# A decoder layer on eight cores: own-token products unsplit and channel-major, whole-sequence tiles first

## What was changed

The order of the weight stream puts the whole-sequence tiles earlier and moves q, C, uq, uk and z between them; the out blocks of the state (out8 to out15) come before those of attention (out0 to out7). Only the 13 whole-sequence blocks are still split; q, C, z and out are unsplit float32, with the weights as the stationary operand, two halves of 64 channels, and the window's 66 tokens moving, so that channels lie on partitions. Attention's values, the state's output and the norms are channel-major too. The squares are added by VectorE and then by a product with ones. The FFN's norm factor is applied to the result of the up product (`up_scaled`). The down product of a chunk comes two chunks after its up product, between the halves of that one, where it came after one's own. The position part of the scores is split. A block is issued once the block three before it has landed and its place is free; the blocks after the first 12 behind xs7 have 37 places (35 before). Places that working tensors use are handed over in groups, each behind a semaphore.

```diff
-    [("kd", KD * 80, True), ("kv0", D, True)]
-    + [(f"q{i}", 2 * R_Q, True) for i in range(4)]
-    + [("kv1", D, True)]
-    + [("B0", D, True), ("B1", D, True)]
-    + [("C0", D, True), ("C1", D, True)]
-    + [(f"uq{i}", min(2, 9 - 2 * i) * BANK, False) for i in range(5)]
-    + [(f"uk{i}", 4 * R_KV, False) for i in range(2)]
-    + [(f"z{k}", D, True) for k in range(KD)]
-    + [(f"uv{i}", 4 * KKV * DV, False) for i in range(2)]
-    + [(f"xs{m}", D, True) for m in range(XT)]
-    + [(f"out{k}", D, True) for k in range(2 * KD)]
-    + [(name, D, False) for c in range(UPC + 1)
-       for name in [f"up{4 * c + i}" for i in range(4) if c < UPC] + [f"dn{2 * c - 2 + i}" for i in range(2) if c]]
+    [("kd", KD * 80, True), ("kv0", D, True), ("kv1", D, True), ("B0", D, True), ("B1", D, True)]
+    + [(f"q{i}", 2 * R_Q, False) for i in range(4)]
+    + [("C0", D, False), ("C1", D, False), ("uq0", 2 * BANK, False), ("xs0", D, True)]
+    + [(f"uq{i}", min(2, 9 - 2 * i) * BANK, False) for i in range(1, 5)]
+    + [("uk0", 4 * R_KV, False), ("xs1", D, True), ("uk1", 4 * R_KV, False), ("xs2", D, True)]
+    + [b for m in range(3, 7) for b in ((f"z{2 * m - 6}", D, False), (f"xs{m}", D, True), (f"z{2 * m - 5}", D, False))]
+    + [("xs7", D, True), ("uv0", 4 * KKV * DV, False)]
+    + [(f"out{k}", D, False) for k in range(KD, KD + 4)]
+    + [("uv1", 4 * KKV * DV, False)]
+    + [(f"out{k}", D, False) for k in [*range(KD + 4, 2 * KD), *range(KD)]]
+    + [(name, D, False) for c in range(UPC + 2)
+       for name in ([f"up{4 * c}", f"up{4 * c + 1}"] if c < UPC else []) + ([f"dn{2 * c - 4}"] if c >= 2 else [])
+       + ([f"up{4 * c + 2}", f"up{4 * c + 3}"] if c < UPC else []) + ([f"dn{2 * c - 3}"] if c >= 2 else [])]
 )
 AT = {name: i for i, (name, _, _) in enumerate(STREAM)}
 SPLITS = [name for name, _, split in STREAM if split]
 SPLIT_AT = {name: j for j, name in enumerate(SPLITS)}
-SLOTS = 9
-PARTS = 7
-EXTRA = 8
-X_HOMES = 4
-MORE = 7
-HOMES = SLOTS + EXTRA + X_HOMES + MORE + PARTS
-FFN = AT["up0"]
-X2_BANKS = (6, 7)
-UP_BANKS = (4, 5, 2, 3)
+PARTS = 3
+RING = 12
...
+ORDER = (
+    [PART_AT + (len(SPLITS) - PARTS + x) % PARTS for x in range(PARTS)]
+    + [WEIGHED_AT, WEIGHED_AT + 1]
+    + [STATE_AT + x for x in range(4)]
+    + [KEYS_AT + x for x in range(6)]
+    + [LATE % RING]
+    + [TOKENS_AT + x for x in range(2)]
+    + [X_AT + x for x in range(8)]
+    + [(LATE + x) % RING for x in range(1, RING)]
+)
+QUEUED = 3
+X_CUTS = ((0, 1), (1, 2), (2, 4), (4, 6), (6, 8))
+UP_BANKS = (0, 1, 2, 3)
...
+            def load(name):
+                i = AT[name]
+                h = home_at(i)
+                if i >= QUEUED:
+                    sp.wait_ge(*landed(STREAM[i - QUEUED][0]))
+                if held(h, i):
+                    sp.wait_ge(s_used, held(h, i)[-1] + 1)
+                sp.dma_start(home[h][:, 0:STREAM[i][1]], weights[name]).then_inc(s_land[i % (QUEUED + 1)], 16)
...
+            late = [name for name, _, _ in STREAM[LATE:]]
+            for x in range(PARTS):
+                sp.wait_ge(*used(SPLITS[len(SPLITS) - PARTS + x]))
+                load(late[x])
 
             sp.wait_ge(s_st, XT // 2)
-            for i in range(FFN + 9, FFN + 15):
-                load(i)
-            sp.dma_start(gain_b[:, :], gains[0:1, :].broadcast_to([WIN, D])).then_inc(s_gain, 16)
+            for name in late[3:5]:
+                load(name)
+
+            sp.wait_ge(s_y, 1)
+            for name in late[5:9]:
+                load(name)
+
+            sp.wait_ge(s_S, RT)
+            for name in late[9:16]:
+                load(name)
+
+            sp.wait_ge(s_ol, 2)
+            for name in late[16:18]:
+                load(name)
+
+            sp.wait_ge(*used("uv1"))
+            for name in late[18:26]:
+                load(name)
+            sp.wait_ge(s_kvt, KKV)
             for h in range(2):
                 sp.dma_start(gain_l[h * OWN:(h + 1) * OWN, :],
                              gains[1:2, h * BANK:(h + 1) * BANK].broadcast_to([OWN, BANK])).then_inc(s_gain, 16)
-            for i in range(AT["out13"], FFN):
-                load(i)
-
-            sp.wait_ge(s_ydiag, GROUPS)
-            for i in range(FFN + 15, FFN + 17):
-                load(i)
-            sp.wait_ge(s_yn, GROUPS)
-            for i in range(FFN + 17, len(STREAM)):
-                load(i)
-            for h in range(2):
-                sp.wait_ge(s_y, h + 1)
-                sp.dma_start(y_t[:, h * BANK:(h + 1) * BANK], y_out[h * OWN:(h + 1) * OWN, :]).then_inc(s_out, 16)
+            for name in late[26:]:
...
+            def mix_gains(dst, gain):
+                step(ve.tensor_tensor(wide(dst).rearrange("p a (m q) -> p a m q", q=WIN),
+                                      pair(3).rearrange("p a (m q) -> p a m q", q=WIN),
+                                      gain.rearrange("p (a m) -> p a m", a=2).unsqueeze(3)
+                                      .broadcast_to([P, 2, KD // 2, WIN]), ALU.mult))
+
+            mix_gains(mix_gf, gain_cf[:, :])
+            mix_gains(mix_g, gain_c[:, :])
+            dve.wait_ge(s_rp, 1)
+            dve.wait_ge(s_xw, 2)
+            done()
             for half in range(2):
-                cols = slice(half * BANK, (half + 1) * BANK)
-
-                dve.wait_ge(s_mixsq, half + 1)
-                step(ve.tensor_tensor(mix_n[:, cols], ps[0:WIN, 2 + half, :], gain_b[:, cols], ALU.mult))
-                if half == 0:
-                    bias_of(col(ST_TAIL + 2, WIN), col(ST_TAIL, WIN), s_mixsq, s_mixb)
-            dve.wait_ge(s_rpost, 1)
+                t = slice(4 * half, 4 * half + 4)
+                step(ve.tensor_tensor(mix_gf[:, t, :], mix_gf[:, t, :], over(rstd_p[:, :], 4), ALU.mult))
+                done()
+                ve.tensor_tensor(x2[:, t, :], mix_gf[:, t, :], xwf[:, t, :], ALU.add).then_inc(s_x2, 1)
...
+            def up_scaled(b):
+                dve.wait_ge(*used(f"up{4 * b + 3}"))
+                if b >= 2:
+                    dve.wait_ge(s_fconv, b - 1)
+                ve.tensor_tensor(u32[b % 2][:, :, :], ps[:, UP_BANKS[b % 4], 0:4 * WIN].rearrange("p (i q) -> p i q", q=WIN),
+                                 over(rstd_f[:, :], 4), ALU.mult).then_inc(s_u, 1)
...
+            def channels(bank, col0, w, moving, first, last, n=WIN):
+                for h in range(2):
+                    ins = mm(ps[h * HP:(h + 1) * HP, bank, col0:col0 + n], w[:, h * HP:(h + 1) * HP], moving, start=first,
+                             stop=last, skip_group_check=True)
+                return ins
...
-            def rows_by(outs, x_hi, x_lo, hi, lo, cols, first, last):
-
-                for out, w in zip(outs, cols):
-                    mm(out, x_hi, hi[:, w], start=first, stop=False)
-                    mm(out, x_lo, hi[:, w], start=False, stop=False)
-                    ins = mm(out, x_hi, lo[:, w], start=False, stop=last)
-                return ins
...
+            def z_block(k):
+                pe.wait_ge(*landed(f"z{k}"))
+                w = block_of(f"z{k}")
+                for m in range(XT):
+                    ins = channels(6 + m // 4, m % 4 * WIN, w[:, m * P:(m + 1) * P], xwn[:, k, CWIN - WIN:],
+                                   k == 0 and m % 4 == 0, k == KD - 1)
+                ins.then_inc(s_used, 1)
...
+            for m in range(3, XT):
+                pe.wait_ge(s_evac, TILE[f"xs{m - 2}"] + 1)
+                tile(f"xs{m}", FRONT)
+                if m == 3:
+                    pe.wait_ge(s_csx, 2)
+                    pe.wait_ge(s_seg2, 2)
+                if m < XT - 1:
+                    z_block(2 * m - 6)
+                if m % 2:
+                    past_state((m - 3) // 2)
+                tile(f"xs{m}", BACK)
+                if m < XT - 1:
+                    z_block(2 * m - 5)
+                turn_values(m - 1)
...
+                    mm(out, qpe_hi[:, q], kpe_hi[:, c0:c1], start=False, stop=False)
+                    mm(out, qpe_hi[:, q], kpe_lo[:, c0:c1], start=False, stop=False)
+                    mm(out, qpe_lo[:, q], kpe_hi[:, c0:c1], start=False, stop=False)
...
+            pe.wait_ge(s_yn, 1)
+            for k in range(KD, 2 * KD):
+                if k == KD + 2:
+                    pe.wait_ge(s_plo, 2 * RT)
+                    latent_values(1)
+                if k == KD + 4:
+                    head_values(1)
+                pe.wait_ge(*landed(f"out{k}"))
+                out_block(k, range(KD), gz[:, k - KD, :]).then_inc(s_used, 1)
+            pe.wait_ge(s_attsum, 1)
+            mm(ps[:, 5, 2 * WIN:3 * WIN], ones[:, :], sum_a[:, :], start=True, stop=True, skip_group_check=True)\
+                .then_inc(s_attss, 1)
+            pe.wait_ge(s_attn, 1)
+            for k in range(KD - 2):
+                pe.wait_ge(*landed(f"out{k}"))
+                out_block(k, range(KD), att_n[:, k, :]).then_inc(s_used, 1)
...
-            for c in range(UPC + 1):
-                if c < UPC:
```

(214 more changed lines are left out.)

1696 lines of the change are left out of this document (772 added, 924 removed).

## The program it belongs to

```python
def reference(...):
    h = jnp.concatenate([meta, x], axis=1)
    for l in range(DEPTH):
        hn = rms_norm(h, norm_mix_pre[l])
        q_c, kv_c, k_pe, z, xbc, dt_raw = split_cols(hn @ w_in[l], IN_SPLITS)   # 384, 256, 64, 1024, 1536, 16
        attn = mla_group(q_c, kv_c, k_pe, ...)          # 8 heads, 128 + 64 query/key, 128 value channels
        ssm = ssd_group(z, xbc, dt_raw, ...)            # 16 heads of 64, state 128, conv of width 4, gate silu(z)
        mix = jnp.concatenate([rms_norm(attn, attn_out_norm[l]), ssm], axis=-1) @ w_out[l]
        h = h + rms_norm(mix, norm_mix_post[l])
        hn = rms_norm(h, norm_ffn_pre[l])
        h = h + rms_norm(conv_ffn(hn, w_up[l], ffn_conv_w[l], ffn_conv_b[l], w_down[l]), norm_ffn_post[l])
    return h[:, N_META:]

def conv_ffn(h, w_up, conv_w, conv_b, w_down):          # w_up 1024 x 5632, w_down 2816 x 1024
    u = causal_dwconv(h @ w_up, conv_w, conv_b)
    g, v = jnp.split(u, 2, axis=-1)
    return (jax.nn.silu(g) * v) @ w_down
```

## Baseline

| | before |
|---|---|
| runs | 360.88, 360.94, 369.32 us, median 360.94 us |
| profiled execution, core 3: span | 361.2 us |
| the eight cores' spans | 342.4 to 361.2 us |
| TensorE busy | 288.3 us (80%), 2901 matmuls |
| VectorE busy | 184.5 us (51%) |
| ScalarE busy | 124.7 us (35%) |
| DMA | 64.44 MB read, 179 GB/s over the span |
| mean granted TensorE clock, core 3 | 0.895 |
| 0 to 220 us: TensorE busy | 190.9 us |
| 220 to 330 us: TensorE busy, DMA | 78.3 us, 292 GB/s |

### Profiler output for the unedited kernel

How to read it: one execution, slowest core, us unless ns; L and a number is a source line. 1 busy time by engine, 2 the same in 40 slices (tenths; PEclk the granted TensorE clock), 3 DMA queues, 4 the chain that set the end, 5 groups by cost and what they waited for, 6 DMA issues and landing times.

```text
span 361.2 us, 6792 instructions; the slowest of 8 cores (342.4 to 361.2 us)
## 1 busy us (share of the span) xinstructions
PE 288.3 (80%) x2901; PEld 235.2 (65%) x2901; DVE 184.5 (51%) x343; ACT 124.7 (35%) x244; POOL 7.1 (2%) x27
## 2 busy tenths in 40 slices
PE   0974999999999999999579959553977677777774
PEld 0863889656666799999579736231866556666662
DVE  2765494396675655788587856043142222113232
ACT  3741642654525744421132338033131111111122
POOL 7000000000000000000000000000000000000000
PEclk9996999896599999999969998958599888889898
DMA  7993722485153514007802699999999999910001
GB/s 160 256 341 108 232 43 75 147 257 152 39 167 116 176 35 141 2 1 240 284 0 61 196 313 321 285 354 326 353 327 329 310 328 328 348 52 2 4 3 29
DMA packets 19343, 65.41 MB, mean 181 GB/s; under 512 B 2281, under 2 KB 2475, under 8 KB 19313
## 3 DMA queue, kind: packets, MB, share of 16 engines
q1 hardware_dynamic: 19153, 64.71, 57.3%
q10 hardware_dynamic: 160, 0.26, 0.2%
HBM read 64.44 MB, written 0.26 MB: 179 GB/s over the span
## 4 chain that ended last, share of the span: by engine, by line
PE 32%; DMA 8%; DVE 7%; ACT 6%; issue 3%; SPq 2%; ACTq 0%; DVEq 0%
PE ps L1562 13%; PE ps L1573 8%; DMA block<-w_out_d 8%; ACT ffn_conv L786 3%; DVE conv L939 2%; PE ps L1450 2%; SPq L410 1%; PE ps L1228 1%; PE ps L1229 1%; PE ps L1230 1%; PE ps L1220 1%; PE ps L1222 1%; PE ps L1221 1%; PE ps L1544 1%; ACT weights_hi L538 1%
## 5 line engine op out<-in xcount | busy, mean ns | idle before, releaser
L1220 PE MATMUL ps<-x_hi,weights_hi 128*128 128x264 f32 (+1 forms) x208 | 62.0, 298 | 11.4 <-DVE weights_lo L831 10.6
L831 DVE TENSOR_TENSOR weights_lo<-block,weights_hi 128x1024 fp32r<-128x1024 f32 (+2 forms) x43 | 50.0, 1185 | 36.6 <-ACT weights_hi L538 36.3
L1221 PE MATMUL ps<-x_lo,weights_hi 128*128 128x264 f32 (+1 forms) x208 | 60.4, 290 | 0.0
L1222 PE MATMUL ps<-x_hi,weights_lo 128*128 128x264 f32 (+1 forms) x208 | 60.2, 290 | 0.0
L538 ACT ACTIVATE weights_hi<-block 128x1024 fp32r<-128x1024 f32 (+2 forms) x43 | 42.7, 1021 | 26.7 <-DMA block<-w_out_d 21.6
L1562 PEld LDWEIGHTS ps<-x_t,block 128*64 128x64 f32 x1408 | 48.1, 150 | 2.9 <-issue 1.9
L1562 PE MATMUL ps<-x_t,block 128*64 128x66 f32 x1408 | 47.9, 234 | 0.3 <-issue 0.3
L1220 PEld LDWEIGHTS ps<-x_hi,weights_hi 128*128 128x128 f32 (+1 forms) x208 | 39.4, 189 | 12.9 <-DVE weights_lo L831 10.8
L1573 PE MATMUL ps<-block,act 128*64 128x256 f32 x176 | 28.6, 483 | 22.9 <-DVE act L1178 22.9
L1221 PEld LDWEIGHTS ps<-x_lo,weights_hi 128*128 128x128 f32 (+1 forms) x208 | 39.5, 190 | 0.1
L1222 PEld LDWEIGHTS ps<-x_hi,weights_lo 128*128 128x128 f32 (+1 forms) x208 | 39.5, 190 | 0.0
(11 more groups left out here) (254 smaller groups left out, 438.2 us busy)
## 6 DMA issues: line engine op xcount, KB each, us to landing
block<-w_up_d SPq DMA_DIRECT2D x44, 512.0 KB, 15.4
block<-w_dn_d SPq DMA_DIRECT2D x22, 512.0 KB, 16.7
block<-w_out_d SPq DMA_DIRECT2D x16, 512.0 KB, 10.4
block<-w_z_d SPq DMA_DIRECT2D x8, 512.0 KB, 5.0
block<-w_xs_d SPq DMA_DIRECT2D x8, 512.0 KB, 4.0
x<-x_t_d SPq DMA_DIRECT2D x8, 264.0 KB, 8.2
block<-w_uq_d SPq DMA_DIRECT2D x4, 512.0 KB, 5.6
block<-w_q_d SPq DMA_DIRECT2D x4, 384.0 KB, 10.1
```

Source lines behind the costliest of these rows:

```text
L831: ve.tensor_tensor(lower_of(SPLITS[j]), block_of(SPLITS[j]), whi[part_at(j)][:, 0:w].bitcast(F32), ALU.subtract).then_inc(s_lo, 1)
L1220: mm(out, hi[:, w], xhi[:, k, c0:c1], start=k == 0, stop=False)
L1221: mm(out, hi[:, w], xlo[:, k, c0:c1], start=False, stop=False)
L1222: ins = mm(out, lo[:, w], xhi[:, k, c0:c1], start=False, stop=k == KD - 1)
```

## Measured

The edit saved 10.8% of the run time.

The changed kernel takes 321.56 us (median of 4, 320.97 to 323.09). Against the kernel before on the same chip the ratio is 0.8925, 95% interval 0.888 to 0.897: faster by 10.75%. The medians, 360.94 and 321.56 us, are 39.4 us apart. The prediction was 301 us. Executions of the kernel before near 370 us had one die disturbed and are left out of the ratio.

What follows compares the result with a forecast made beforehand. The prediction took TensorE to bound most of the kernel, 288.3 us busy of 361.2 us. Its terms, 361 - 11 - 10 - 20 - 18, gave 302 us; it predicted 301 us, range 282 to 325 us.

Steps and rivals of the forecast that it cites:

- Less work for TensorE: z and out as 192 unsplit tiles save 11 us; attention, q, state, norms and scores about 10 us more.
- Waits ahead of the FFN: Before the FFN, 30 of 43 splits go, with much of the waits for weights_lo and ssm_lo: 20 us saved.
- The later down product: In the FFN, the down product one chunk later removes most of TensorE's 22.9 us waits for act; 18 us counted.
- The weight stream "could end near 200 us and has slack": Whole kernel: reading 64.4 MB of weights, about 330 GB/s where unbroken, could end near 200 us.
- Three blocks queued could hold the stream at 181 GB/s: Weight stream: stays at 181 GB/s, 64.4 MB take 356 us, kernel ends near 370 us; slower by over 2%: 0.03.

## Afterwards

### Why the prediction had the direction right and the gain too large

The change brings 10.75%, from 360.94 to 321.56 us; the prediction was 301 us, a gain of 60 (its terms add up to 302 us). The main cause of the gain is what went ahead of the FFN: TensorE starts the up product at 223.7 us and not at 257.4 us. That is read from the two traces: of the 33.7 us, 24.3 us are work of TensorE (213.1 to 188.8 us busy) and 9.4 us idle time. The FFN behind it is 8.3 us shorter. Two runs bear on the rest: with the down product put back to its old place the kernel took 321.11 us, no different from 321.56 us, so that part carries none of the gain within the change; and with 47 of 66 FFN blocks cut to a quarter of their bytes it took 304.24 us, so the transfers are what keeps the gain from being larger.

- **Less work for TensorE (forecast 11 us for the z and out products and 10 us estimated for the rest, 21 us in all).** Right in sum, and a little low: 24.3 us. The changed kernel's trace has 8.3 us busy for the 64 tiles of out on the state's side, 8.0 us for attention's and 9.2 us for z, 0.125 to 0.144 us a tile, near the 0.118 us taken from the up product. The size of the old products was off: the 144 of z and out were busy 41.6 us in the kernel before, 0.29 us each, and not 34 us. So z and out gave about 16 us and all the rest 8 us; how these 8 us divide was not measured.
- **Waits ahead of the FFN (forecast 20 us).** This step failed in size: 9.4 us. The waits named did go (weights_lo 10.6 to 2.1 us, ssm_lo 8.7 to none, the second norm's 6.5 to none), 23.7 us. I counted no new ones. TensorE now waits longer for the convolutions and the state behind them: 7.0 us for x_weighted, 7.5 us for the copied state and 3.5 us for a convolution, where the kernel before had 6.0, 3.6 and none; the rest is in small waits of up to 2.4 us. Read from the two traces, not tested by a run.
- **The later down product (forecast 18 us).** This is the step that failed most: within the change it is worth nothing (321.11 us without it, 321.56 us with it), and the FFN as a whole got 8.3 us shorter. By itself it works: in the kernel before, with nothing else changed, it gave 345.07 us, a gain of 3.9% or 14 us. In the changed kernel the weight transfers set the end: with 47 of 66 FFN blocks cut to a quarter of their bytes it takes 304.24 us, near the 301 us predicted. The prediction had the 100 us of transfers for the FFN in view and gave them about 5 us (22.9 down to 18). They took 17.3 us. The reading behind the step was off as well. It had each chunk run up, taps, gate and down one after another. In the kernel before, ScalarE's program put the gate of a chunk behind the taps of the next one, and the down product waited 2.3 us a chunk for that late gate. The change moves the gate up too, which the prediction did not reckon with; with the down product at its old place and the gate moved up, TensorE waited 1.1 us for act in all, before 22.9 us. How much of this is the gate's new order and how much is covered by the waits for blocks (12.0 us in that run) stays open, as no run has the old order of the gate in the changed kernel.
- **The weight stream "could end near 200 us and has slack".** Wrong, and it is one reason why the step before failed. A block needs a free place, and places come free as TensorE works: up to 203 us the DMA queue waited 95.6 us for them. So the stream is far behind: at 223.7 us the core had moved 180 GB/s x 223.7 us = 40 MB, and the other 24.7 of its 64.97 MB, at the 281 GB/s it had from there on, take 88 us, to 311.6 us. The kernel ends 8 us after. In the kernel before, the stream ended at 316 us and the kernel 45 us later; the change takes away this lag and hardly moves the stream.
- **Three blocks queued could hold the stream at 181 GB/s (the rival named as strongest).** The depth does lower the rate (three blocks in about 5.5 us, 277 GB/s between 203 and 311 us, against 329 GB/s from 223 to 316 us in the kernel before), but not to 181 GB/s. And lifting it is no cure: with eight queued the rate was 331 GB/s and the kernel took 323.13 us, as TensorE then paused 14.3 us in 57 for its own instructions. With eight queued and a quarter of the bytes these pauses were gone and the time was 304.96 us.

### What to carry to other kernels

A saving ahead of a stream-bound stage is worth what is left of the lag between the stream and the engine: compute when the last byte can land, from when places come free, before adding up savings. Two savings that each hold alone need not add: the later down product alone gave 14 us, the rest of the change without it 10.6%, 38 us, and both together no more than that. Ask which limit stands behind the one that is lifted, and read in every engine's program, not only in TensorE's, what a late tile waits for. A deeper DMA queue can starve the engine it feeds: with eight blocks queued the rate rose from 279 to 331 GB/s and TensorE paused 14.3 us in 57 for loads of its own instructions. Idle time marked "issue" at even distances, here 127 matmuls and as many weight loads, is the sign.

### What the runs showed that was not expected

- **Late instructions.** TensorE stood still 2.0 us between 240 and 297 us at 279 GB/s, 14.3 us at 331 GB/s, and not at all at 72 and 64 GB/s, with the same instructions. The kernel before streams as fast and shows 0.3 us of such pauses in its FFN beside 22.9 us of waits for act; with the down product put off and these waits gone, 13.6 us of pauses appeared, all while the stream ran. That the waits had hidden the pauses is read from this.
- **Two halves beat one whole tile.** A float32 tile of 128x128 with 66 columns moving, written as two products of 64 stationary columns, took 1.02 us of weight loads for eight tiles of z; written as one product each, eight tiles took 1.87 us. First the line of the changed kernel's timeline, then that of the kernel with whole tiles (start us, us); both were granted the full clock at that moment, 1.00 over 116 to 118 us and over 122 to 124.3 us:

```profile
116.29 1.02 PEld L1213 LDWEIGHTS ps<-x_window_normed,block 128*64 128x64 f32 x32
```

```profile
122.32 1.87 PEld L1212 LDWEIGHTS ps<-x_window_normed,block 128*128 128x128 f32 x16
```

- **And the clock fell.** Where the products of the window follow one another, the kernel with whole tiles was granted 0.51 to 0.52 of the clock, the 1.2 GHz level, from 200 to 470 us. Before it fell TensorE had been busy 32.1 of 40 us at 0.88; after it TensorE was busy 180 of 180 us, and the clock did not rise. The changed kernel, with halves, had 0.91 to 0.94 in the same products. The Trainium skill, page "TensorE: Matmul & The Clock Gate", section "Part 1: The HAM clock gate", says that activity releases the throttle; here the trace differs, since an engine busy all the time stayed at the lower level. That both effects together made the time 478 us, 157 us more, is read from the traces; no run has one of them alone.
